# First halves of the output products moved into the attention's last steps, and the local block's values into its step 1

## What was changed

At both blocks, the first half of output item 1 (24 matmuls) is moved from behind `attend` into `fill(9)`, ahead of the values product of the last pair. With this, chunk 10 is item 1's first half and chunk 11 item 0's second half (19 and 20 in block 1), and the pages that hold their high parts change.

In the local block, the values are computed in `fill(1)` in a bank of their own, query chunk 2 is whole in `fill(2)`, query chunk 3 stays in `fill(3)` and `fill(4)`, and item 0's first half moves from `fill(8)` and `fill(9)` to `fill(7)` and `fill(8)`. ACT copies the values out in its step 1, and takes input block 0 in step 5 and block 1 in step 6 (before: steps 6 and 7). DVE makes input blocks 0 and 1 in step 6 (before: 7) and chunk 19's low part in step 7 (before: 5). PE waits for the values ahead of the first product with them.

```diff
@@ -1051,18 +1051,19 @@
                     value_unit("vB1", ("e_in", 3), 1, page_high[12], x, (i % 2,), 3)
                 else:
                     tokens_half("e_out", 0, ("e_out", 0), 0, page_high[11], y, split_ready(3), blocks=(i % 2,), banks=(2, 3))
+                if i == 9:
+                    tokens_half("e_out", 1, ("e_out", 1), 0, page_high[12], y, banks=(0, 1))
 
             attend(heads, early_fill, {4: ("qkB_ready", 1), 6: ("qkB_ready", 2)},
                    {0: ("vA_ready", NB), 4: ("vB_ready", 1), 6: ("vB_ready", 2)})
-            tokens_half("e_out", 0, ("e_out", 0), 1, page_high[12], y, split_ready(3))
-            tokens_half("e_out", 1, ("e_out", 1), 0, page_high[1], y, banks=(0, 1))
+            tokens_half("e_out", 0, ("e_out", 0), 1, page_high[1], y, split_ready(3))
             tokens_half("e_out", 1, ("e_out", 1), 1, page_high[12], y)
             spread("ffn0", tm(11))
             ffn("ffn0", 0)
 
             spread("att1", tm(11))
             x = {"hi": page_part[8], "lo": page_part[9]}
-            split_chunk(("o_kv", 0), 0, page_high[5], ("vS",))
+            split_chunk(("o_kv", 0), 0, page_high[5], ("kS",))
             w = {"hi": page_high[5].rearrange("p (k c) -> p k c", c=T), "lo": chunk_of(slot_low[slot_no(item_no[("o_kv", 0)])], 0)}
             o = take("kS")
             for k in range(KD):
@@ -1071,14 +1072,19 @@
                 for n, (wp, xp) in enumerate(PARTS):
                     last = mm(o[:, 0:T], w[wp][:, k, 0:P], x[xp][:, k, :], k == 0 and n == 0, k == KD - 1 and n == 2)
             give(last, "kS")
-            o = take("vS")
-            for b in range(NB):
-                for k in range(KD):
-                    for n, (wp, xp) in enumerate(PARTS):
-                        last = mm(o[:, b * P:(b + 1) * P], x[xp][:, k, b * P:(b + 1) * P], w[wp][:, k, P:2 * P],
-                                  k == 0 and n == 0, k == KD - 1 and n == 2)
-            give(last, "vS")
-            release(("o_kv", 0), "vS")
+            kv = w
+
+            def window_values():
+
+                o = take("vS", 3)
+                for b in range(NB):
+                    for k in range(KD):
+                        for n, (wp, xp) in enumerate(PARTS):
+                            last = mm(o[:, b * P:(b + 1) * P], x[xp][:, k, b * P:(b + 1) * P], kv[wp][:, k, P:2 * P],
+                                      k == 0 and n == 0, k == KD - 1 and n == 2)
+                give(last, "vS")
+                release(("o_kv", 0), "vS")
+
             split_unit("qS0", ("o_in", 0), 0, page_high[6], x)
             qS, kS = fm(2), page(11)[:, 0:T]
             vS = page(11)[:, T:2 * T].rearrange("p (b c) -> p b c", b=NB)
@@ -1090,17 +1096,20 @@
 
                 if i == 0:
                     split_unit("qS1", ("o_in", 0), 1, page_high[3], x, bank=2)
-                elif i < 3:
-                    split_unit("qS2", ("o_in", 1), 0, page_high[4], x, (i - 1,), 3)
+                elif i == 1:
+                    window_values()
+                elif i == 2:
+                    split_unit("qS2", ("o_in", 1), 0, page_high[4], x, bank=2)
                 elif i < 5:
-                    split_unit("qS3", ("o_in", 1), 1, page_high[3], x, (i - 3,), 2)
-                elif i >= 8:
-                    tokens_half("o_out", 0, ("o_out", 0), 0, page_high[4], y, split_ready(4), blocks=(i - 8,), banks=(2, 3))
-
-            pe.wait_ge(*V("kvS_ready", 2))
-            attend(heads, late_fill, {2 * n: ("qS_ready", n + 1) for n in range(4)}, {})
-            tokens_half("o_out", 0, ("o_out", 0), 1, page_high[3], y, split_ready(4))
-            tokens_half("o_out", 1, ("o_out", 1), 0, page_high[4], y, banks=(0, 1))
+                    split_unit("qS3", ("o_in", 1), 1, page_high[3], x, (i - 3,), 3)
+                elif i in (7, 8):
+                    tokens_half("o_out", 0, ("o_out", 0), 0, page_high[4], y, split_ready(4), blocks=(i - 7,), banks=(2, 3))
+                elif i == 9:
+                    tokens_half("o_out", 1, ("o_out", 1), 0, page_high[3], y, banks=(0, 1))
+
+            pe.wait_ge(*V("kvS_ready", 1))
+            attend(heads, late_fill, {2 * n: ("qS_ready", n + 1) for n in range(4)}, {0: ("kvS_ready", 2)})
+            tokens_half("o_out", 0, ("o_out", 0), 1, page_high[4], y, split_ready(4))
             tokens_half("o_out", 1, ("o_out", 1), 1, page_high[3], y)
             spread("ffn1", tm(11))
             ffn("ffn1", 1)
@@ -1590,11 +1599,8 @@
             spread_high("att1", page_part[8], "att1")
             v = await_full(act_e, "kS")
             act(page(11)[:, 0:T], v[:, 0:T], ACT.Copy, "kS")
-            v = await_full(act_e, "vS")
-            act(page(11)[:, T:2 * T], v[:, 0:T], ACT.Copy, "vS")
             st.settle()
-            act_e.sem_inc(S("kvS_ready"), 2)
-            split_high(MIXER_PAIRS + 15)
+            act_e.sem_inc(S("kvS_ready"), 1)
 
             def queries_out(n):
 
@@ -1603,6 +1609,7 @@
                 st.settle()
                 act_e.sem_inc(S("qS_ready"), 1)
 
+            split_high(MIXER_PAIRS + 15)
             queries_out(0)
             late = lambda i: V("swa_o_ready", 2 * i + 2)
 
@@ -1613,14 +1620,19 @@
                     queries_out(1)
                 elif i == 1:
                     split_high(MIXER_PAIRS + 17)
+                    v = await_full(act_e, "vS")
+                    act(page(11)[:, T:2 * T], v[:, 0:T], ACT.Copy, "vS")
+                    st.settle()
+                    act_e.sem_inc(S("kvS_ready"), 1)
                 elif i == 3:
                     queries_out(2)
                     split_high(MIXER_PAIRS + 18)
                 elif i == 5:
                     queries_out(3)
                     split_high(MIXER_PAIRS + 19)
-                elif i in (6, 7):
-                    input_high(page_part[9], fm(12), late, blocks=(i - 6,))
+                    input_high(page_part[9], fm(12), late, blocks=(0,))
+                elif i == 6:
+                    input_high(page_part[9], fm(12), late, blocks=(1,))
 
             attend([("swa", n) for n in range(SWA_HEADS // 2)], True, late_between)
             input_high(page_part[9], fm(12), late, blocks=(2, 3))
@@ -2357,10 +2369,10 @@
 
             def late_lows(i):
 
-                for at, upto in ((0, 16), (1, 17), (3, 18), (5, 19)):
+                for at, upto in ((0, 16), (1, 17), (3, 18), (7, 19)):
                     if i == at:
                         split_low(MIXER_PAIRS + upto)
-                if i == 7:
+                if i == 6:
                     input_low(4, page_part[8], fm(12), page_part[9], (0, 1))
 
             attend([("swa", n, swa_t, lambda g: 2.0 ** (-0.5 * (g // 2 + HEADS * (g % 2) + 1))) for n in range(SWA_HEADS // 2)],
```

## The program it belongs to

```
hn = rmsnorm(h)
block 0:  h += concat(mla_attention(8 heads), dilated_attention(8 heads)) @ w_out
block 1:  qkv = hn @ w_qkv          # 1024 query, 128 key, 128 value columns
          h += local_attention(q, k, v, 16 heads, window 128, sinks) @ w_out
then      h += (silu(hn @ w_gate) * (hn @ w_up)) @ w_down     # 22 blocks of columns
```

## Where the time went without the edit

| what | value |
|---|---|
| median of three runs | 1573.73 us (1573.54 to 1577.72) |
| the profiled execution's own time | 1572.25 us |
| its span | 1570.5 us |
| PE busy | 1403.4 us, 89% of the span |
| DVE busy, ACT busy | 681.3 us (43%), 539.2 us (34%) |
| TensorE clock, mean | 0.948 of full |

### Its profile

How to read it: one execution, slowest core, us unless ns; L and a number is a source line. 1 busy time by engine, 2 the same in 40 slices (tenths; PEclk the granted TensorE clock), 3 DMA queues, 4 the chain that set the end, 5 groups by cost and what they waited for, 6 DMA issues and landing times.

```text
span 1570.5 us, 25652 instructions
## 1 busy us (share of the span) xinstructions
PE 1403.4 (89%) x10776; PEld 1138.4 (72%) x10776; DVE 681.3 (43%) x1023; ACT 539.2 (34%) x849; POOL 46.8 (3%) x53
## 2 busy tenths in 40 slices
PE   6999998999968997887897869888999987799997
PEld 5988997988855554444454437868999975699997
DVE  4444697635650110100110146675455547555554
ACT  2452576135321110100110124554334436543433
POOL 0000000400011000000000000000000000000000
PEclk8997998989969999999999999999999998999999
DMA  7440543111288999999999992234544621254520
GB/s 297 168 155 13 203 161 108 56 55 55 94 348 354 427 428 429 427 427 429 427 428 429 426 396 112 81 121 161 201 167 181 234 87 55 94 189 174 200 80 27
DMA packets 28589, 349.59 MB, mean 223 GB/s; under 512 B 3169, under 2 KB 3425, under 8 KB 4706
## 3 DMA queue, kind: packets, MB, share of 16 engines
q1 hardware_dynamic: 28370, 347.46, 55.4%
q10 hardware_dynamic: 144, 1.05, 0.2%
HBM read 347.45 MB, written 1.05 MB: 222 GB/s over the span
## 4 chain that ended last, share of the span: by engine, by line
PE 62%; DMA 19%; DVE 10%; ACT 5%; issue 3%; POOL 0%; DVEq 0%; SPq 0%; POOLq 0%; ACTq 0%
PE psum L416 61%; DMA ring<-in_w 19%; ACT pages L1129 3%; DVE slot_lo L1713 2%; PE psum L515 1%; ACT w_hi L1158 1%; DVE pages L2193 1%; DVE pages L1848 1%; ACT mix_hi L1158 1%; DVE pages L2197 1%; DMA ab<-in_w_ab 0%; DVE pages L2226 0%; DVE pages L1674 0%; DVE pages L2196 0%; DVE pages L2282 0%
## 5 line engine op out<-in xcount | busy, mean ns | idle before, releaser
L416 PE MATMUL psum<-ring,pages 128*64 128x256 f32 (+1 forms) x1796 | 273.1, 460 | 56.6 <-DMA ring<-in_w 36.8
L416 PEld LDWEIGHTS psum<-ring,pages 128*64 128x64 f32 x1796 | 132.1, 143 | 179.0 <-issue 86.2
L416 PE MATMUL psum<-pages 64*64 64x64 f32 (+8 forms) x2528 | 217.0, 300 | 20.1 <-ACTq L1604 5.3
L416 PEld LDWEIGHTS psum<-pages 128*64 128x64 f32 (+3 forms) x2528 | 158.6, 150 | 76.8 <-issue 29.4
L416 PE MATMUL psum<-x_hi,gu_hi 128*128 128x256 f32 x704 | 200.8, 285 | 4.5 <-DVE x_lo L1700 2.3
L416 PE MATMUL psum<-x_lo,gu_hi 128*128 128x256 f32 x704 | 200.6, 285 | 0.0
L416 PE MATMUL psum<-x_hi,gu_lo 128*128 128x256 f32 x704 | 200.6, 285 | 0.0
L416 PE MATMUL psum<-h_hi,mix_hi 128*128 128x256 f32 x512 | 149.6, 292 | 1.1 <-DVE slot_lo L1713 1.1
L416 PE MATMUL psum<-h_lo,mix_hi 128*128 128x256 f32 x512 | 147.8, 289 | 0.0
L416 PE MATMUL psum<-h_hi,slot_lo 128*128 128x256 f32 x512 | 147.6, 288 | 0.0
L1713 DVE TENSOR_TENSOR slot_lo<-ring,mix_hi 128x2048 fp32r<-128x2048 f32 x44 | 102.4, 2332 | 101.2 <-ACT mix_hi L1158 100.9
(11 more groups left out here) (222 smaller groups left out, 2114.0 us busy)
## 6 DMA issues: line engine op xcount, KB each, us to landing
ring<-in_w SPq DMA_DIRECT2D x72, 2048.0 KB, 22.9
ring<-in_ffn SPq DMA_DIRECT2D x44, 1536.0 KB, 6.7
ring<-in_w_in SPq DMA_DIRECT2D x16, 2048.0 KB, 8.2
pages<-in_w SPq DMA_DIRECT2D x16, 2048.0 KB, 24.0
pages<-in_w SPq DMA_DIRECT2D x16, 1024.0 KB, 24.6
ring<-in_e_in SPq DMA_DIRECT2D x3, 2048.0 KB, 13.9
ring<-in_w_pa SPq DMA_DIRECT2D x2, 2048.0 KB, 8.3
ring<-in_w_pb SPq DMA_DIRECT2D x2, 2048.0 KB, 8.4
```

The costliest lines, as they stand in the source:

```text
L416: return pe.matmul(o, lhsT, rhs, start=start, stop=stop, skip_group_check=True)
```

## Expected

Bound by engine hand-overs inside block 1's attention and by PE alone at each attention's end. Block 0 +6.4 and block 1 -1.4 give +5.0 us: 1572.25 becomes 1577.25 profiled, 1578.7 as median; range 1573.5 to some 1583.

## Measured

About level: a run takes 0.31% more time than it did.

The changed kernel takes 1577.63 us (median of 12 runs, 1574.05 to 1583.27), the kernel before 1573.63 us in the runs beside it: a ratio of 1.0031, 95% interval 1.0017 to 1.0045, which is +4.9 us (2.7 to 7.1); the two medians differ by 4.0 us. The profiled execution takes 1578.35 us with a span of 1576.6 us, 6.1 us more than before.

What follows compares the result with a forecast made beforehand.

Steps and rivals of the forecast that it cites:

- Sum: Whole kernel: block 0 +6.4 and block 1 -1.4, together +5.0 us.
- Start of block 1, -5.3: Block 1's start: values no longer ahead of query chunk 0, so everything behind starts 5.3 us earlier; other end -4.8.
- rival 2: Block 1, step 2: query chunk 2 doesn't fit, 1.7 to 3 us come back; total +6.7 to +8; chance 0.12.
- Steps 5 to 9, -2.5: Block 1: output copy 3.0 us late, but 24 matmuls worth 5.5 us gone behind it; ends 0 and -3.
- Block 0's move, 0: End of block 0: moved matmuls delay the output copy by the 5.5 us they save behind it; 0 us.
- rival 4: Block 0: the 24 matmuls fill a hole before the last values product, up to 5.5 us; no chance of its own.
- The split of chunk 11 (20), +3.9: Behind each last output copy: PE waits for this split, resuming 5.3 instead of 1.4 us later; +3.9 us per block.
- rival 3: Both blocks: split in time if ACT copies 3.9 us earlier; -7.8 us, 1565.9; chance 0.08.
- The last chunk, +0.5: Each block: chunk 12 (21) late, its low part behind the first residual piece on DVE; +0.5 us, ends 0 and 0.7.
- The clock, +2.0: Each block, behind the 5.3 us pause: PE's clock falls to half level; +2.0 us, ends 1.3 and 3.0.
- rival 1: Both blocks: clock stays up behind the new pauses, 4.0 us go; total +1.0 us, 1574.7; chance 0.14.

Runs made afterwards that it cites:

- Experiment 8: Experiment 7's kernel with block 1's ACT copy of input block 1 ahead of pair 6's exponentials; 1560.93 us, 0.9924 of the kernel before.
- experiment 7: Changed kernel, both blocks: chunk 11 (20) split before the last output copy, chunk 12 (21) ahead of the feed-forward chunk; 1567.91 us, 0.9966 of the kernel before.
- Experiments 1: Changed kernel with chunks 11 and 20 split before the last output copy, ahead of input blocks 2 and 3; 1565.93 us, 0.9966 of the kernel before.
- experiment 2: Changed kernel with 36 unused matmuls ahead of each second half of item 0; 1573.09 us, 1.0004 of the kernel before.
- experiment 3: Kernel before with the change's block 0 hunks alone; 1581.25 us, 1.0061 of the kernel before.
- experiment 6: Changed kernel with item 1's first half back behind the attention at both blocks, the rest kept; 1564.48 us, 0.9949 of the kernel before.

## Afterwards

### Why the prediction was right, by its own steps

- **Sum.** Forecast +5.0 us, timed +4.9 (2.7 to 7.1). In the profile the stages moved +7.4, so the terms have to be looked at one by one.
- **Start of block 1, -5.3.** Measured -5.5 up to pair 3's scores and -5.1 from pair 4's on. For the scores query chunk 2 fits in step 2, as reckoned: DVE reads pair 3's 5.5 us earlier. For the transposes behind them it does not quite fit, which the prediction did not look at: they waited for DVE before and wait for PE now, and 0.4 us come back. That is rival 2 in small; at its price of 1.7 to 3 us it is out.
- **Steps 5 to 9, -2.5.** Right in kind, 0.5 us too good: -2.0. Beside the start's -5.1, pair 6's scores gained 2.6 us (forecast 2.6), pair 7's lost 0.8 instead of 0.4: ACT began pair 6's exponentials some 0.3 us later than reckoned, and DVE's wait for input block 1 ends behind them (2.02 us, ended by ACT L1180). The rest followed: the copy is 3.5 us late, not 3.0. Experiment 8 takes just this wait away and gets 2.2 us.
- **Block 0's move, 0.** Shown: last transposes to output copy grew by 5.44 us, and experiment 7, with no wait behind the copy, has 18.01 us (12.57 + 5.44) where before had 18.02. No hole was filled there, so rival 4 is out too.
- **The split of chunk 11 (20), +3.9.** Copy to PE 5.33 and 5.32 us, forecast 5.3; the wait ends at DVE's low part, as named. Experiments 1 and 7 remove it by order alone, which also shows rival 3's mechanism: it is right, only its condition did not hold in the kernel as changed. Its price was -7.8 us; experiments 1 and 7 were timed at -5.3 each, and the stages of experiment 7 give -7.1.
- **The last chunk, +0.5.** 0.4 us in block 0 and 0.2 in block 1 with the clock down, since the half-level matmuls give DVE more time, and 0.7 with it up (experiment 2).
- **The clock, +2.0.** The mechanism is right, rival 1 out, and this term of the sum was mis-sized: 15 matmuls took 6.23 us (block 0) and 6.42 us (block 1) in place of 3.4, so 2.8 and 3.0 us, the upper end given; experiment 2 puts it at 2.8 and 2.9. The mean over four earlier stretches was too low: twice the loss, some 5.7 and 6.0 us at half level, is as long as the longest of the four. The Trainium skill (TensorE: Matmul & The Clock Gate, "HAM oscillation — how this bites in real kernels") says that a wait between dense bursts can put the clock back; the trace agrees (PEclk 0.50 behind 5.37 us of wait, 1.00 in experiment 2 with the wait filled).

With the terms as measured, the sum for the profile is block 0: 3.9 + 0.4 + 2.8 = +7.1; block 1: -5.1 - 2.0 + 3.9 + 0.2 + 3.0 = 0.0, together +7.1 against +7.2 and +0.1 read off the stages. So the terms were 2.1 us short in sum (clock 0.8 and 1.0, steps 5 to 9 0.5, the start 0.2, less 0.1 and 0.3 for the last chunks), and that the timed figure fell on the forecast is in part luck, within the 2.2 us to either side of its interval. What in the earlier stages varies stays open. In block 1 part of the spread is the clock: it fell behind pauses in experiment 3 which it got through before.

### What to carry to other kernels

When a product is moved ahead of a wait, the next thing on that engine moves up to the wait too: look at what it needs and at where that is made, since the moved work no longer covers it. Matmuls shifted across the last hand-over gain nothing where the earlier side has no idle time: in block 0 there was none, and experiment 7 leaves 0.0 us there. Before undoing such a change, try to move the operand's preparation to the place where the new order wants it: here that turned +0.3% into -0.8%, with two other waits that then came to light.

### What was not expected of the hardware

- Two short pauses close together (0.95 and 1.46 us, 0.88 us of work between) were followed by half-level matmuls in experiment 6, while the 1.4 us behind the last output copy alone did no harm. That such a pair of pauses is enough is not shown: the kernel before has 0.95 and 1.38 us with 0.88 us of work between, and its clock held (1337.00:1341.00).
- The same code with nearly the same pauses kept its clock in one execution and lost it in another (experiment 3: PEclk 1.00 and 0.50 in the same step, 2.2 us). Why stays open.
- Work that nothing needs, put into a wait, paid: 36 unused matmuls ahead of each second half took 2.5 us off each block, by the clock alone.
